# Prompt indexer on stacked fp16 halves, with gate steps between its matmuls; fp16 state products and bf16 decay rows

**Profiler page.** One profiled execution on the slowest core, in us unless ns is written; L12 is line 12 of the kernel. 1 busy time (PEld: TensorE's weight loads), 2 busy tenths in 40 slices (PEclk: granted clock), 3 DMA queues, 4 the chain that ended last, 5 costly groups with the idle time before them and its releaser, 6 DMA issues.

```text
span 1862.2 us, 37116 instructions
## 1 busy us (share of the span) xinstructions
PE 1780.5 (96%) x15536; PEld 1498.8 (80%) x15536; DVE 907.6 (49%) x1719; ACT 589.8 (32%) x962; POOL 239.5 (13%) x306
## 2 busy tenths in 40 slices
PE   5999998999999999999988999999999999999997
PEld 4878885888888888877675888888887877788886
DVE  6221227445678878845313444444444355552224
ACT  5212225333223222334337222222225322222333
POOL 4574001720000000020220000000000000000000
PEclk9999999999999999999989999999998999999999
DMA  8254331543343333232331222222223255554334
GB/s 247 82 137 135 90 102 43 140 112 89 94 108 90 90 104 98 69 103 57 87 97 49 52 70 70 70 70 70 70 70 87 75 148 155 150 154 118 99 101 184
DMA packets 291168, 188.01 MB, mean 101 GB/s; under 512 B 12399, under 2 KB 276848, under 8 KB 289202
## 3 DMA queue, kind: packets, MB, share of 16 engines
q1 hardware_dynamic: 267190, 154.77, 30.3%
q0 software_dynamic: 7168, 16.80, 3.1%
q10 hardware_dynamic: 16692, 14.75, 2.4%
HBM read 167.44 MB, written 19.03 MB: 100 GB/s over the span
## 4 chain that ended last, share of the span: by engine, by line
PE 85%; DVE 7%; ACT 4%; issue 2%; DMA 1%; ACTq 0%; POOL 0%; DVEq 0%; SPq 0%
PE pj L590 65%; PE mb L909 3%; PE mb L899 2%; ACT wsp L1119 2%; DVE wsp L1508 2%; DVE idx L1615 2%; PE pj L569 1%; PE mb L918 1%; PE mb L984 1%; PE pj L1047 1%; PE pj L788 1%; PE mb L968 1%; PE mb L679 1%; DMA UA<-in_x_prompt_dram 1%; PE mb L778 1%
## 5 line engine op out<-in xcount | busy, mean ns | idle before, releaser
L590 PE MATMUL pj<-hT,wsp 128*128 128x260 f16 x8640 | 1041.2, 276 | 12.0 <-ACT UA L1144 3.5
L590 PEld LDWEIGHTS pj<-hT,wsp 128*128 128x128 f16 x8640 | 842.3, 98 | 163.9 <-issue 34.3
L1508 DVE SCALAR_TENSOR_TENSOR wsp<-raw,wsp 128x2048 f16<-128x2048 f32 x120 | 274.5, 2288 | 243.5 <-ACT wsp L1119 231.4
L1119 ACT ACTIVATE wsp<-raw 128x2048 f16<-128x2048 f32 x121 | 230.3, 1903 | 138.4 <-PE pj L590 129.0
L590 PE MATMUL pj<-UB,wsp 128*128 128x260 f16 x2112 | 240.9, 273 | 0.0
L590 PEld LDWEIGHTS pj<-UB,wsp 128*128 128x128 f16 x2112 | 203.3, 97 | 43.3 <-issue 12.1
L469 POOL DMA_INDIRECT UB<-in_cache_kidx_dram,off_i x128 | 146.2, 1142 | 230.9 <-PE mb L679 154.4
L590 PE MATMUL pj<-UA,wsp 128*128 128x260 f16 x768 | 88.4, 273 | 0.7 <-issue 0.7
L590 PEld LDWEIGHTS pj<-UA,wsp 128*128 128x128 f16 x768 | 74.3, 97 | 12.4 <-issue 1.0
L1144 ACT ACTIVATE UA<-pj 128x520 f32 (+1 forms) x28 | 16.9, 603 | 204.6 <-PE pj L590 197.1
L2091 DVE TENSOR_TENSOR UA<-mb,hT 128x512 f32<-128x512 f32 (+1 forms) x18 | 11.4, 631 | 114.9 <-ACT hT L1441 108.1
(11 more groups left out here) (462 smaller groups left out, 1844.4 us busy)
## 6 DMA issues: line engine op xcount, KB each, us to landing
raw<-in_w_in_dram SPq DMA_DIRECT2D x92, 1024.0 KB
raw<-in_w_o_dram SPq DMA_DIRECT2D x16, 1024.0 KB
raw<-in_w_pa_dram SPq DMA_DIRECT2D x16, 512.0 KB
raw<-in_w_pb_dram SPq DMA_DIRECT2D x16, 512.0 KB
gates<-kIT ACTq DMA_DIRECT2D x16, 260.0 KB, 2.0
idx<-gates SPq DMA_DIRECT2D x16, 260.0 KB, 2.9
UA<-in_x_prompt_dram SPq DMA_DIRECT2D x4, 1024.0 KB, 12.4
UB<-in_state_ssm_dram POOLq DMA_DIRECT2D x16, 256.0 KB, 5.8
```

Source lines behind the costliest of these rows:

```text
L590: m = te.matmul(pj[pair][:, half, 0:HALF], wsp[:, slot, ws, k0 + k, :], rhs[:, k, xs, half * HALF:half * HALF + HALF], start=(k == 0 and w ...
L1119: sc.activation(wsp[:, slot, 0, :, :].rearrange("p k n -> p (k n)"), raw[:, slot, :, :].rearrange("p k n -> p (k n)"), ACT.Copy, scale=W_S ...
L1508: ve.scalar_tensor_tensor(out=wsp[:, slot, 1, :, :].rearrange("p k n -> p (k n)"), in0=raw[:, slot, :, :].rearrange("p k n -> p (k n)"), s ...
```

**Old kernel.**

| what | value |
|---|---|
| three runs | 1855.14, 1859.76, 1861.73 us, median 1859.76 us |
| profiled execution | 1863.97 us, span 1862.2 us |
| busy share of the span | TensorE 96%, its weight loads 80%, VectorE 49%, ScalarE 32%, GpSimd 13% |
| mean granted clock of TensorE | 0.983 of full speed |
| chain that ended last | TensorE 85%, VectorE 7%, ScalarE 4%, issue 2%, DMA 1% |

**Computes.**

```python
u = rmsnorm(x, pre_norm) @ w_in          # q,k,v | indexer q,k,w | zA | q,k,v of DeltaNet | a,b | zB | gA | gB
# branch A: indexer (16 heads of 64) picks 256 (sample) or 128 (prompt) keys, then attention
s = einsum('bthd,bld->bthl', q_idx, k_idx) * IDX_DIM ** -0.5
scores = einsum('bthl,bth->btl', relu(s), w_idx) * IDX_HEADS ** -0.5
sel = top_k(where(causal, scores, -inf), n_sel)
yA = (sparse_attend(q, k[sel], v[sel]) * silu(zA)) @ w_pa
# branch B: gated DeltaNet, 8 heads of 128, here in chunks; one step for each sample
decay = exp(where(incl, cumsum(g)[:, None] - cumsum(g)[None, :], -inf))
S = S * exp(g_last) + (k * exp(g_last - g)).T @ v_new
yB = (rmsnorm_head(delta_out) * silu(zB)) @ w_pb
y = x + rmsnorm((sigmoid(gA) * yA + sigmoid(gB) * yB) @ w_o, post_norm)
```

**Change tried.** Four things change. (1) In the indexer the prompt's queries and keys become fp16 halves; a query tile's rows hold one head's 64 high rows and, in the other 64, its low rows, which a matmul with a swap matrix moves there (`q_turn`); one 128-row product and one of 64 rows replace a float32 product. (2) One gate step follows every second indexer product, 24 in all; the sample indexer has five in place of eight behind each of its eight scores. The first gate tile's evacuation and two weight splits move accordingly. (3) The sample states' rank-one products take stacked fp16 halves, in two matmuls. (4) The rows of cumulated decay, four float32 products a head, become one bf16 product with rows prepared once from three bf16 parts.

```diff
@@ -148,6 +148,11 @@
...
+        q_rest = [UBf[:, x:x + 256].bitcast(F16) for x in (12800, 13056)]
+        kI16 = UBf[:, 4096:4608].bitcast(F16).rearrange("p (s n) -> p s n", s=2)
+        qi_s = UBf[:, 15872:15936].rearrange("p (m b) -> p m b", m=8)
+        swap16 = UBf[:, 15936:16000].bitcast(F16)
+        qpair = UA[:, U_QI:U_QI + 8, :].rearrange("p a b -> p (a b)").bitcast(F16).rearrange("p (m e n) -> p m e n", m=8, e=2)
...
-        vexp = [R2[0:64, 512 * i:512 * i + 512].rearrange("p (r n) -> p r n", r=4) for i in range(2)]
-        kns = gv[0:64, 8:12, :].rearrange("p a b -> p (a b)")[:, 0:P]
+        vexp = [R2[:, 256 * i:256 * i + 256].bitcast(F16).rearrange("p (r n) -> p r n", r=4) for i in range(2)]
+        k16 = gv[:, 8:12, :].rearrange("p a b -> p (a b)")[:, 0:P].bitcast(F16).rearrange("p (s n) -> p s n", s=2)
+        v16 = gsm[:, 0, :].bitcast(F16)
+        pick = gsm[:, 1, :]
+        kv_dup = qm[:, 0:256]
...
+        gsf = gsm[:, :, :].rearrange("p a b -> p (a b)")
+        cum_rows = gsf[0:96, 0:256].bitcast(BF16).rearrange("p (c n) -> p c n", c=4)
+        cum3 = gsf[:, 256:352]
+        c16 = gsf[:, 352:400].bitcast(BF16)
+        r32 = gsf[:, 400:432]
+        of_head = gsf[0:96, 432:436].bitcast(BF16)
+        of_chunk = gsf[0:96, 436:440]
+        of_both = gsf[0:96, 440:452]
+        of_head32 = gsf[0:96, 452:460]
...
@@ -521,14 +538,14 @@
...
-            pool.wait_ge(s_tsb, 2)
+            pool.wait_ge(s_tsb, 4)
...
-                    g.tensor_tensor(vexp[j % 2], gsm[0:64, 0:2, :].rearrange("p a b -> p (a b)").unsqueeze(1).broadcast_to([64, 4, P]),
-                                    ident[0:64, bass.ds(16 * i + 4 * j, 4)].unsqueeze(2).broadcast_to([64, 4, P]), ALU.mult).then_inc(s_vx, 1)
+                    g.tensor_tensor(vexp[j % 2], v16.unsqueeze(1).broadcast_to([P, 4, P]),
+                                    pick[:, bass.ds(16 * i + 4 * j, 4)].unsqueeze(2).broadcast_to([P, 4, P]), ALU.mult).then_inc(s_vx, 1)
...
@@ -635,12 +652,23 @@
                 m = te.transpose(mb[t // 4][:, (t % 4) * P:(t % 4) * P + n], kin[0:n, t, :, :].rearrange("p a b -> p (a b)"),
                                  ident[0:n, 0:n])
             m.then_inc(kiT_ps, 1)
-            with pe.Fori(1, 5) as i:
+            with pe.Fori(1, 3) as i:
                 tiles_b(i, range(4))
 
+            def q_turn(m_):
+                pe.wait_ge(proj_evac, 12 + m_ + 1)
+                if m_ < 2:
+                    pe.wait_ge(parT_sb, 3)
+                else:
+                    pe.wait_ge(xT_sb, 17 + m_ - 1)
+                te.matmul(mb[2 + m_ % 2][:, :], swap16, q_rest[m_ % 2], start=True, stop=True).then_inc(parT_ps, 1)
+            for c in range(12, 20):
+                tiles_b(c // 4, (c % 4,))
+                if c > 12:
+                    q_turn(c - 13)
 
             pe.wait_ge(proj_evac, 20)
-            pe.wait_ge(kiT_sb, 2)
+            pe.wait_ge(kiT_sb, 3)
             for t in range(5):
                 n = TOK[t]
                 if t >= 2:
@@ -650,10 +678,14 @@
...
-
-            te.matmul(mb[2][:, 0:64], swap[:, :], UA[:, U_QI:U_QI + 8, NP:T], start=True, stop=True).then_inc(q_swap, 1)
+                else:
+                    q_turn(7)
+
+            pe.wait_ge(xT_sb, 17 + 7)
+            te.matmul(mb[2][:, 0:64], swap[:, :], qi_s, start=True, stop=True).then_inc(q_swap, 1)
             gate_part(1)
             pe.wait_ge(w_x, 1)
+            pe.wait_ge(xT_sb, 17 + 8)
             te.matmul(mb[3][:, 0:P], ones[0:NS, :], xw[:, :, :], start=True, stop=True).then_inc(q_swap, 1)
             gate_part(1)
             pe.wait_ge(qw_done, 2)
@@ -664,8 +696,12 @@
                 if n >= 4:
                     pe.wait_ge(idx_relu, n - 3)
                 lo = 64 * (hh % 2)
-                te.matmul(mb[n % 4][:, 0:P * (t + 1)], UA[lo:lo + 64, U_QI + hh // 2, tok(t)],
-                          kIT[lo:lo + 64, 0:P * (t + 1)], start=True, stop=True).then_inc(idx_ps, 1)
+                te.matmul(mb[n % 4][:, 0:P * (t + 1)], qpair[:, hh // 2, hh % 2, tok(t)],
+                          kI16[:, 0, 0:P * (t + 1)], start=True, stop=False)
+                te.matmul(mb[n % 4][:, 0:P * (t + 1)], qpair[lo:lo + 64, hh // 2, hh % 2, tok(t)],
+                          kI16[lo:lo + 64, 1, 0:P * (t + 1)], start=False, stop=True).then_inc(idx_ps, 1)
+                if n % 2:
+                    gate_part(1)
             gate_part(2)
             pe.wait_ge(idx_relu, 48)
 
@@ -701,7 +737,7 @@
...
-                gate_part(8)
+                gate_part(5)
...
@@ -866,15 +902,17 @@
...
-            zb_part(32)
+            zb_part(16)
+            pe.wait_ge(dec_v, 3)
+            pe.wait_ge(nq_rt, nq_ln(15))
+            te.transpose(sums_ps[2][0:96, 0:P], cum3, ident[:, :]).then_inc(dec_ps, 1)
+            zb_part(16)
             pe.wait_ge(nq_done, 16)
-            pe.wait_ge(dec_v, 2)
+            pe.wait_ge(dec_v, 4)
 
             for h in range(BH):
-                for c in range(TT):
-                    m = te.matmul(mb[2][:, c * P:c * P + P], gv[:, 0, c * BH + h:c * BH + h + 1].broadcast_to([P, P]),
-                                  tri_le[:, :], start=True, stop=True)
-                m.then_inc(g_row, 1)
+                te.matmul(mb[2][:, :], of_head[:, h:h + 1].broadcast_to([96, P]), cum_rows.rearrange("p c n -> p (c n)"),
+                          start=True, stop=True).then_inc(g_row, 1)
...
@@ -972,8 +1010,8 @@
...
-            te.transpose(mb[2][0:64, 0:P], gsm[:, 5, :], ident[:, :])
-            te.transpose(mb[2][0:64, P:2 * P], gsm[:, 6, :], ident[:, :]).then_inc(s_tps, 1)
+            te.transpose(mb[2][:, 0:P], kv_dup[:, 0:P], ident[:, :])
+            te.transpose(mb[2][:, P:2 * P], kv_dup[:, P:2 * P], ident[:, :]).then_inc(s_tps, 1)
...
@@ -981,7 +1019,9 @@
...
-                te.matmul(mb[2 + j % 2][:, :], kns, vexp[j % 2].rearrange("p r n -> p (r n)"), start=True, stop=True).then_inc(s_op, 1)
+                vx = vexp[j % 2].rearrange("p r n -> p (r n)")
+                te.matmul(mb[2 + j % 2][:, :], k16[:, 0, :], vx, start=True, stop=False)
+                te.matmul(mb[2 + j % 2][:, :], k16[0:64, 1, :], vx[0:64, :], start=False, stop=True).then_inc(s_op, 1)
...
@@ -1184,10 +1224,19 @@
...
-            sc.activation(kIT[:, 0:NP], mb[0][:, :], ACT.Copy).then_inc(kiT_sb, 1)
+            sc.activation(kI16[:, 0, :], mb[0][:, :], ACT.Copy, scale=X_SC).then_inc(kiT_sb, 1)
             sc.activation(kIT[:, NP:T], mb[1][:, 0:NS], ACT.Copy).then_inc(kiT_sb, 1)
-            with act.Fori(1, 5) as i:
+            with act.Fori(1, 3) as i:
                 evac_in(UA, i, G_B, 0)
+            for c in range(12, 20):
+                act.wait_ge(proj_done, c + 1)
+                sc.activation(qi_s[:, c - 12, :], pj[c % 2][:, 1, HALF - NS:HALF], ACT.Copy, scale=UNSC)
+                for e in range(2):
+                    rows = slice(64 * e, 64 * e + 64)
+                    m = sc.activation(qpair[rows, c - 12, e, :].rearrange("p (h n) -> p h n", h=2), pj[c % 2][rows, :, 0:HALF],
+                                      ACT.Copy, scale=UNSC * X_SC)
+                m.then_inc(x_hi, 1)
+                hi(c % 2, 16 * ((c + 2) // 2 + 1), c + 1)
...
@@ -1213,8 +1262,10 @@
                 if n >= 4:
                     act.wait_ge(idx_acc, n - 3)
                 sc.activation(rel[:, n % 4, 0:L], mb[n % 4][:, 0:L], ACT.Relu).then_inc(idx_relu, 1)
-
-            act.wait_ge(kv_out, 32 * 5 + 16 * 5)
+                if n == 20:
+                    act.wait_ge(kv_out, 32 * 5 + 16 * 5)
+                    gate_out_tile(0, gate_e[0])
...
@@ -1223,9 +1274,9 @@
...
-                if b:
-                    gate_out_tile(b - 1, gate_e[(b - 1) % 2])
-            gate_out_tile(7, gate_e[1])
+                if b != 3:
+                    f = b + 1 if b < 3 else b
+                    gate_out_tile(f, gate_e[f % 2])
...
@@ -1401,8 +1452,8 @@
...
-            sc.activation(kns, mb[2][0:64, 0:P], ACT.Copy).then_inc(s_tsb, 1)
-            sc.activation(gsm[0:64, 0:2, :].rearrange("p a b -> p (a b)"), mb[2][0:64, P:2 * P], ACT.Copy).then_inc(s_tsb, 1)
+            sc.activation(k16[:, 0, :], mb[2][:, 0:P], ACT.Copy).then_inc(s_tsb, 1)
+            sc.activation(v16, mb[2][:, P:2 * P], ACT.Copy).then_inc(s_tsb, 1)
...
@@ -1578,14 +1629,41 @@
...
+            dve.wait_ge(kiT_sb, 1)
+            ve.tensor_copy(swap16, swap[:, :])
+            ve.scalar_tensor_tensor(out=kI16[:, 1, :], in0=mb[0][:, :], scalar=X_SC, in1=kI16[:, 0, :],
...
             for u in range(2, 4):
...
-            with dve.Fori(1, 5) as i:
+            with dve.Fori(1, 3) as i:
...
                     lo(u % 2, 4 * i + (u + 3))
...
+            def q_lower(m_):
+                dve.wait_ge(parT_ps, 19 + m_ + 1)
+                for e in range(2):
+                    rows = slice(64 - 64 * e, 128 - 64 * e)
+                    m = ve.tensor_copy(qpair[rows, m_, e, 0:NP], mb[2 + m_ % 2][rows, :])
```

(59 more changed lines are left out.)

**Predicted.** TensorE, busy for 96% of the span, was taken to bound the kernel almost everywhere except the prompt indexer, paced by VectorE's additions. Indexer 11, state products 10.4 and decay rows 6 us summed to 27 us, so 1832 us, range 1822 to 1846.

**Outcome.** Run time stayed within half a per cent, down by 0.49%.

The changed kernel takes 1848.99 us in the median of seven runs, the kernel before 1861.73 us beside it: ratio 0.9951, interval 0.9932 to 0.9971, or some 9 us off where 27 were forecast (the two medians lie 12.7 us apart; the interval stands for 5 to 13 us). The profiled execution took 1856.3 us (span 1854.6 us, granted clock 0.981). That is the slowest of the seven, and it still shows where the time went. A stage here runs from its first matmul to that of the next one named; the columns are us.

The account below looks back on a forecast made before the run.

Parts of the forecast that it names:

- three terms: Whole kernel: prompt indexer stage 11 us, rank-one state products 10.4 us, decay rows 6 us, summed to 27 us gained.
- The new scores need about 17 us: Prompt indexer: 96 fp16 passes of 384 columns on average take about 17 us; the stage gives about 11 us.
- that chain: Prompt indexer: VectorE's chain of additions, 48 at 0.73 us, about 35 us, the length of the stage.
- The 24 steps taken out of the sample indexer: Sample indexer: 24 gate steps, 17.3 us of TensorE's work, taken out and put under VectorE's chain in the prompt indexer.
- Eight swap products: Cost set against the indexer's gain: eight swap products, about 2 us.
- Decay rows: DeltaNet heads: rows fall from 8.4 us to eight passes, 1.9 us, and one transpose, giving about 6 us.
- the waits of VectorE behind them keep their length: Behind the decay rows: VectorE's waits stay as long as before, in the term giving about 6 us.
- State products: Rank-one state products: fall from 18.0 us to 32 passes of 512 columns, about 7.6 us; 10.4 us off TensorE's path.
- The strongest way to slower: Eight query tiles' handover (ScalarE, VectorE, split) comes bare by some 4 us a tile, making about 1866 us; slower: 0.03.

**Why the prediction was wrong.**

It said 1832 us in 1822 to 1846; the change gave 1848.99 us, faster as forecast but by 9 us by the ratio (0.9951) instead of 27 us. **The main cause: of three terms only the state products reached the end. The largest part of the indexer's gain was lost because about 0.1 us of weight load stood bare on either side of each 64-row matmul, so that the scores took 25 us of TensorE and not 17; and the decay rows' gain came back as a wait on weight splits, which grew from 3.0 to 8.3 us.** With both mended, full rows in the second matmuls and VectorE's split moved, the kernel took 1832.91 us, ratio 0.9881 to the kernel before, a gain of 22 us (that 1832 us was also the forecast is chance, as the kernel before took 1854.76 us beside it).

*"The new scores need about 17 us, so scores and gate steps together are about as long as that chain"* (11 us expected of the indexer, nothing gained in the profiles). This step failed: it is the largest of three losses, some 5 us of the 11, beside 4 us in the sample indexer and 2 us in the input groups and their transposes. The rate was taken from a stream of full-row matmuls, which hide each weight load. A score is a 128-row and a 64-row matmul, and neither's load was hidden: 0.31 to 0.32 us a matmul at 512 columns against 0.215 us with full rows. The 96 matmuls took 25.4 us and, with the gate steps, made TensorE the pace of the stage, 44.2 us, where VectorE's additions had paced it at 34.8 us. With the second matmul on all 128 rows the stage took 37.1 us, about what the forecast had; 3.2 us of the 7.1 came back as a longer sample indexer. The Trainium skill, page "TensorE: Matmul & The Clock Gate", section "LDWEIGHTS (loading the stationary operand)", says a load's length goes by its columns and not by its rows; the trace agrees, 97 ns for 128 rows and 92 ns for 64. The same page of the Trainium skill, under "What overlaps and what doesn't" in its part on packing small matmuls, says loads overlap running matmuls only when the row group differs. Here loads from full rows to full rows were hidden though both use all rows, and there the measurement decides; those between 64 and 128 rows, which share rows, were bare.

*The 24 steps taken out of the sample indexer as 17.3 us.* It shrank by 13.2 us. Gate tiles no longer end just ahead of a score, and the next tile's first step waited, six times in the sample indexer and 4.0 us in all, for ScalarE to empty the one accumulator pair. With the steps taken out of the prompt indexer again these waits were gone.

*Eight swap products as about 2 us.* The input groups grew by 4.3 us. The trace shows 1.3 us more of waiting for a weight split (3.8 against 2.5 us), and 2.7 us of waiting for the last query tile's low half where 0.8 us went to the last evacuation before; this was read from the trace and not tried by itself.

*Decay rows: "about 6 us", "the waits of VectorE behind them keep their length".* The first half held (8.4 to 3.0 us on TensorE), the second failed. The wait behind them grew from 3.0 to 8.3 us, since it hangs on a chain of ScalarE's emptying of the gate tile and the two splits, which starts from the end of a gate tile ahead of the decay rows. With VectorE's split moved, 6.1 us went out of the stage; with float32 rows put back on top of that, the stage rose from 371.0 to 374.3 us, and the ratio from 0.9903 to 0.9946 with intervals that just overlap. So the rows are worth some 3 us once the split is moved; with it in place the stage took 377.1 us against 377.6 us before.

*State products: 10.4 us.* The mechanism was right, the size off: 8.0 us from the first to the last product. The bare loads make up the difference: with full rows the stretch lost another 3.2 us.

*The strongest way to slower*, the query tiles' handover at 4 us each, came bare at the last tile alone, the 2.7 us of waiting above; the input groups lost 4.3 us in all.

What stays open: the kernel with the state products alone measured 0.9977 against 0.9951 for the whole change, with overlapping intervals. That this part carries the whole gain rests on the stages. The total times scatter for a reason of their own: the stretch from the sample states' first products to the first rank-one product, which no edit was meant to shorten, took 53.0 to 61.3 us in the eight profiled executions, at mean granted clocks of 1.00 down to 0.86. In the profiles of the kernel before and the changed one it took 61.3 and 61.2 us, so their stages compare at like clocks there. What made the clock differ from run to run was not tried.

**What to carry to other kernels.**

Take a matmul's price from matmuls of the same row count and with the same neighbours: a 64-row half beside full-row ones brought a bare weight load before it and behind it, and a product on all 128 rows was cheaper than one on 64. Before work on the bounding engine is counted as gained, follow the next wait behind it to where its chain starts; if that lies ahead of the shortened work, the gain returns as waiting. When filler steps (here the gate steps, which give TensorE work between the products of another stage) are dealt elsewhere, see where their tiles now end, and whether something else runs while the accumulator is emptied.

**What the runs showed of the hardware beyond that.**

The bare load does not need a change of row count. In the kernel before, two float32 matmuls of 512 columns on 64 rows, one behind the other (L984), took 1.06 us until the next gate step began, 0.53 us of it from the first to the second. Two on 128 rows (L857) took 0.85 us, 0.43 us of it from the first to the second:

```profile
1003.40 1.02 PE L857 MATMUL pj<-UA,ones 128*128 128x512 f32 x2
1004.25 0.83 PE L590 MATMUL pj<-hT,wsp 128*128 128x260 f16 x6
...
1484.63 1.12 PE L984 MATMUL mb<-UA,gv 64*128 64x512 f32 x2
1485.69 5.54 PE L590 MATMUL pj<-UB,wsp 128*128 128x260 f16 x48
```

So the price, about 0.1 us, could be read before the change. Two fp16 matmuls on 64 rows, one behind the other, stand in no run here. A 96-row bf16 matmul of 512 columns between full-row ones was followed by its neighbour after 0.22 us, so the bare load showed at 64 rows and not at 96.

And faster scores slowed their stage: without gate steps the fp16 indexer ran at a granted clock of 0.55 and took 44.6 us (0.50 for the last 39 us, though TensorE was busy throughout them), where the float32 one ran at 0.95 and took 34.8 us. With gate steps between them the same scores ran at a clock of 1.00 and took 44.2 us, the 24 steps included.
